# A Mamba scan whose products go head by head instead of chunk by chunk

## What was changed

The decay rows are spread by head: one product of 512 columns for each head instead of one of 128 columns for each chunk and head. The order of the outputs is by head too. The state products leave the sum: they take C unscaled and the states of two heads at once (128 rows), go to banks 6 and 7 after the spread rows there have been used, and VectorE multiplies them in the bank by the exponentials (384 columns) and adds them to the skip sum. For these exponentials the rows of two heads are spread into 64 partitions each, by two further products of 512 columns with a selector that ScalarE writes for each group. GpSimd's scaling of C goes.

```diff
-        ecs, cs = own_buf("ecs", [2, HG, LANES]), own_buf("cs", [2, HG, LANES])
+        ecs = own_buf("ecs", [2, TOK])
+        pair_pick = own_buf("pair_pick", [2, LANES], F32R)
...
-        def cumulated(e, s, c):
-
-            for r in range(HG):
-                last = e.matmul(bank[7 - c % 2][:, r * LANES:(r + 1) * LANES], pick[:, 4 * s + r:4 * s + r + 1].to_broadcast([LANES, LANES]), rows[:, c * LANES:(c + 1) * LANES], start=True, stop=True)
-            ssd_products.took(f"a{c}", last)
+        def cumulated(e, s, r):
+
+            ssd_products.took(f"a{r}", e.matmul(bk[7 - r % 2], pick[:, 4 * s + r:4 * s + r + 1].to_broadcast([LANES, LANES]), rows[:, :], start=True, stop=True))
+
+        def cumulated_pair(e, s, i):
+
+            ssd_products.took(f"w{i}", e.matmul(bk[7 - i], pair_pick[:, i], rows[:, :], start=True, stop=True))
...
-        def outputs(e, s, c):
-
-            for r in range(HG):
+        def outputs(e, s, r):
+
+            for c in range(CHUNKS):
                 o = bank[4 + r // 2][(r % 2) * HP:(r % 2 + 1) * HP, c * LANES:(c + 1) * LANES]
-                last = e.matmul(o, xdt[:, c, r], decays[:, c, r], start=True, stop=(c == 0))
-                if c:
-                    last = e.matmul(o, state[:, c - 1, r], cs[:, c % 2, r], start=False, stop=True)
-            ssd_products.took(f"y{c}", last)
+                last = e.matmul(o, xdt[:, c, r], decays[:, c, r], start=True, stop=True)
+            ssd_products.took(f"y{r}", last)
+
+        def from_states(e, s, i):
+
+            for c in range(1, CHUNKS):
+                cc = slice(c * LANES, (c + 1) * LANES)
+                last = e.matmul(bank[7 - i][:, cc], state[:, c - 1, 2 * i:2 * i + 2].rearrange("p r w -> p (r w)"), bct[:, s % 2, 1, cc], start=True, stop=True)
+            ssd_products.took(f"z{i}", last)
...
             elif k == 4:
                 e.wait_ge(ssd_normed.sem, ssd_normed.before("yg1", s))
                 ssd_products.took("n2", new_states(e, s, 2))
-                e.wait_ge(ssd_gaps.sem, ssd_gaps.at("m1", s))
-                e.wait_ge(ssd_exps.sem, ssd_exps.at("x1", s))
-                cumulated(e, s, 3)
+                for i in range(2):
+                    e.wait_ge(ssd_gaps.sem, ssd_gaps.at(f"m{2 + i}", s))
+                    e.wait_ge(ssd_exps.sem, ssd_exps.at("pp", s))
+                    cumulated_pair(e, s, i)
                 e.wait_ge(ssd_inputs.sem, ssd_inputs.at("cbm", s))
-                e.wait_ge(ssd_masked.sem, ssd_masked.at("M0", s))
-                outputs(e, s, 0)
-                e.wait_ge(ssd_masked.sem, ssd_masked.at("M1", s))
-                e.wait_ge(ssd_states.sem, ssd_states.at("S1", s))
-                e.wait_ge(ssd_c_decayed.sem, ssd_c_decayed.at("c1", s))
-                outputs(e, s, 1)
+                for r in (0, 1):
+                    e.wait_ge(ssd_masked.sem, ssd_masked.at(f"M{r}", s))
+                    outputs(e, s, r)
             else:
-                for c in (2, 3):
-                    e.wait_ge(ssd_masked.sem, ssd_masked.at(f"M{c}", s))
-                    e.wait_ge(ssd_states.sem, ssd_states.at(f"S{c}", s))
-                    e.wait_ge(ssd_c_decayed.sem, ssd_c_decayed.at(f"c{c}", s))
-                    outputs(e, s, c)
+                for r in (2, 3):
+                    e.wait_ge(ssd_masked.sem, ssd_masked.at(f"M{r}", s))
+                    outputs(e, s, r)
+                e.wait_ge(ssd_states.sem, ssd_states.at("S3", s))
+                for i in range(2):
+                    e.wait_ge(ssd_exps.sem, ssd_exps.at(f"x{i}", s))
+                    from_states(e, s, i)
...
@@ group_vector
             elif k == 4:
+                gaps(e, s, 2)
+                gaps(e, s, 3)
...
-                gaps(e, s, 2)
             elif k == 5:
-                gaps(e, s, 3)
...
@@ tail_vector
                 for i in range(2):
                     d0 = PC["d_skip"][0] + 2 * p + i
+                    later = slice(LANES, TOK)
+                    e.wait_ge(ssd_products.sem, ssd_products.at("y3", p))
                     ssd_skipped.took(f"ud{i}", e.scalar_tensor_tensor(uu[:, i], xt[:, p % 2, i], par[:, d0:d0 + 1], bk[4 + i], ALU.mult, ALU.add))
+                    e.wait_ge(ssd_products.sem, ssd_products.at(f"z{i}", p))
+                    e.wait_ge(ssd_exps.sem, ssd_exps.at(f"x{i}", p))
+                    ssd_skipped.took(f"di{i}", e.tensor_tensor(bank[7 - i][:, later], bank[7 - i][:, later], ecs[:, i, later], ALU.mult))
+                    ssd_skipped.next(e, p).took(f"ui{i}", e.tensor_tensor(uu[:, i, later], uu[:, i, later], bank[7 - i][:, later], ALU.add))
...
+        def state_exps(e, s, i):
+
+            e.wait_ge(ssd_skipped.sem, ssd_skipped.before(f"di{i}", s))
+            e.wait_ge(ssd_products.sem, ssd_products.at(f"w{i}", s))
+            ssd_exps.took(f"x{i}", e.activation(ecs[:, i], bk[7 - i], ACT.Exp))
...
+                ssd_exps.took("pp", e.activation(pair_pick.rearrange("p i (h w) -> p (i h) w", h=2), pick[:, 4 * s:4 * s + 4].bitcast(F32).unsqueeze(2).to_broadcast([LANES, HG, HP]), ACT.Copy))
...
@@ group_pool
-            elif k >= 4:
-                for c in ((1, 2) if k == 4 else (3,)):
...
-                    ssd_c_decayed.took(f"c{c}", e.tensor_tensor(cs[:, c % 2], ccol, ecs[:, c % 2], ALU.mult))
```

More of the change, by code:

```diff
@@ L1543, in program @@
         ssd_turned = Steps(sem("ssd_turned"), "tx0 tx1 tb")
-        ssd_products = Steps(sem("ssd_products"), "cb a0 a1 n1 a2 n2 a3 y0 y1 y2 y3")
+        ssd_products = Steps(sem("ssd_products"), "cb a0 a1 n1 a2 a3 n2 w0 w1 y0 y1 y2 y3 z0 z1")
         ssd_sums = Steps(sem("ssd_sums"), "sum")
@@ L1550, in program @@
         ssd_masked = Steps(sem("ssd_masked"), "M0 M1 M2 M3")
-        ssd_skipped = Steps(sem("ssd_skipped"), "ud0 ud1")
+        ssd_skipped = Steps(sem("ssd_skipped"), "ud0 di0 ui0 ud1 di1 ui1")
         ssd_normed = Steps(sem("ssd_normed"), "rg yg0 yg1")
         ssd_b_kept = Steps(sem("ssd_b_kept"), "bt")
-        ssd_exps = Steps(sem("ssd_exps"), "e0 e1 x1 e2 x2 e3 x3")
+        ssd_exps = Steps(sem("ssd_exps"), "pp e0 e1 e2 e3 x0 x1")
         ssd_squares = Steps(sem("ssd_squares"), "q0 q1")
@@ L1559, in program @@
         ssd_weighted = Steps(sem("ssd_weighted"), "xw")
-        ssd_c_decayed = Steps(sem("ssd_c_decayed"), "c1 c2 c3")
         ssd_gated = Steps(sem("ssd_gated"), "uz0 uz1")
@@ L1659, in group_tensor @@
                     e.wait_ge(dt_steps.sem, dt_steps.at("z"))
-                e.wait_ge(ssd_skipped.sem, ssd_skipped.before("ud1", s))
+                e.wait_ge(ssd_skipped.sem, ssd_skipped.before("ui1", s))
                 b, c_ = bct[:, s % 2, 0], bct[:, s % 2, 1]
@@ L1675, in group_tensor @@
                     e.wait_ge(rows_ready, 1)
-                e.wait_ge(ssd_gaps.sem, ssd_gaps.before("m2", s))
-                e.wait_ge(ssd_exps.sem, ssd_exps.before("x2", s))
+                e.wait_ge(ssd_skipped.sem, ssd_skipped.before("ui1", s))
                 cumulated(e, s, 0)
-                e.wait_ge(ssd_gaps.sem, ssd_gaps.before("m3", s))
-                e.wait_ge(ssd_exps.sem, ssd_exps.before("x3", s))
                 e.wait_ge(ssd_roots.sem, ssd_roots.before("sd", s))
@@ L1688, in group_tensor @@
                 ssd_products.took("n1", new_states(e, s, 1))
-                e.wait_ge(ssd_gaps.sem, ssd_gaps.at("m0", s))
-                cumulated(e, s, 2)
+                for r in (2, 3):
+                    e.wait_ge(ssd_gaps.sem, ssd_gaps.at(f"m{r - 2}", s))
+                    cumulated(e, s, r)
             elif k == 4:
@@ L1693, in group_tensor @@
                 ssd_products.took("n2", new_states(e, s, 2))
-                e.wait_ge(ssd_gaps.sem, ssd_gaps.at("m1", s))
-                e.wait_ge(ssd_exps.sem, ssd_exps.at("x1", s))
-                cumulated(e, s, 3)
+                for i in range(2):
+                    e.wait_ge(ssd_gaps.sem, ssd_gaps.at(f"m{2 + i}", s))
+                    e.wait_ge(ssd_exps.sem, ssd_exps.at("pp", s))
+                    cumulated_pair(e, s, i)
                 e.wait_ge(ssd_inputs.sem, ssd_inputs.at("cbm", s))
-                e.wait_ge(ssd_masked.sem, ssd_masked.at("M0", s))
-                outputs(e, s, 0)
-                e.wait_ge(ssd_masked.sem, ssd_masked.at("M1", s))
-                e.wait_ge(ssd_states.sem, ssd_states.at("S1", s))
-                e.wait_ge(ssd_c_decayed.sem, ssd_c_decayed.at("c1", s))
-                outputs(e, s, 1)
-            else:
-                for c in (2, 3):
-                    e.wait_ge(ssd_masked.sem, ssd_masked.at(f"M{c}", s))
-                    e.wait_ge(ssd_states.sem, ssd_states.at(f"S{c}", s))
-                    e.wait_ge(ssd_c_decayed.sem, ssd_c_decayed.at(f"c{c}", s))
-                    outputs(e, s, c)
+                for r in (0, 1):
+                    e.wait_ge(ssd_masked.sem, ssd_masked.at(f"M{r}", s))
+                    outputs(e, s, r)
+            else:
+                for r in (2, 3):
```

(44 more changed lines are left out.)

## The program it belongs to

```python
def step(state, inp):                                    # one chunk of tokens
    x_c, a_c, b_c, c_c = inp                             # x_c: dt-scaled input, a_c: log decay
    acs = jnp.cumsum(a_c, axis=1)
    seg = acs[:, :, None] - acs[:, None, :]
    decay = jnp.exp(jnp.where(causal, seg, -jnp.inf))
    cb = jnp.einsum("blgn,bsgn->blsg", c_c, b_c)
    y_diag = jnp.einsum("blsgr,bsgrp->blgrp", cb[..., None] * decay, x_c)
    y_off = jnp.einsum("blgn,bgrpn->blgrp", c_c, state) * jnp.exp(acs)[..., None]
    to_end = jnp.exp(acs[:, -1:] - acs)
    new_state = (state * jnp.exp(acs[:, -1])[..., None, None]
                 + jnp.einsum("blgn,blgrp->bgrpn", b_c, x_c * to_end[..., None]))
    return new_state, y_diag + y_off
...
y = y + d_skip * xs                                      # then gated by silu(z), normed by group, projected
```

## The kernel as it stood

| | |
|---|---|
| time, median of 3 runs | 1965.65 us (1965.1 to 1967.33) |
| profiled execution: its time, its span | 1965.32 us, 1963.5 us |
| granted TensorE clock | 0.998 of full speed |
| busy over the span: TensorE, VectorE, ScalarE, GpSimd | 97%, 63%, 47%, 20% |
| busy from 1300 to 1600 us (six stretches of 50 us added): TensorE, VectorE | 299.8 us, 232.1 us |
| VectorE's `gaps` (128x512), mean of one, 1270 to 1640 us | 680 ns |
| GpSimd's C scaled by decays (128x512), 24 of them | 32.4 us, 1350 ns each |

### Its profile

One profiled execution on the slowest core, in us unless ns is written; L12 is line 12 of the kernel. 1 busy time (PEld: TensorE's weight loads), 2 busy tenths in 40 slices (PEclk: granted clock), 3 DMA queues, 4 the chain that ended last, 5 costly groups with the idle time before them and its releaser, 6 DMA issues.

```text
span 1963.5 us, 26966 instructions
## 1 busy us (share of the span) xinstructions
PE 1902.3 (97%) x9396; PEld 1532.6 (78%) x9396; DVE 1234.2 (63%) x1797; ACT 923.7 (47%) x1563; POOL 384.4 (20%) x252
## 2 busy tenths in 40 slices
PE   5999999999999999999999999999999999999997
PEld 3778788888888666788888887788888887777776
DVE  8954443343459787543343459888768866778763
ACT  4864432232335576532232334455555553466662
POOL 6942100000045000200000045033323325000002
PEclk9999999999999999999999999999999999999999
DMA  5213333333333211233333333222222222222222
GB/s 206 47 31 127 96 96 96 96 96 96 97 97 96 66 44 44 86 96 96 96 96 96 97 96 96 76 76 76 66 85 76 76 72 84 81 65 66 74 65 75
DMA packets 54522, 166.98 MB, mean 85 GB/s; under 512 B 13216, under 2 KB 13344, under 8 KB 53920
## 3 DMA queue, kind: packets, MB, share of 16 engines
q1 hardware_dynamic: 54432, 165.78, 27.9%
HBM read 161.30 MB, written 2.10 MB: 83 GB/s over the span
## 4 chain that ended last, share of the span: by engine, by line
PE 74%; DVE 14%; ACT 6%; issue 3%; DMA 1%; DVEq 0%; ACTq 0%; SPq 0%
PE bank L183 14%; PE bank L185 14%; PE bank L184 14%; PE bank L1581 4%; PE bank L1583 4%; PE bank L1582 4%; PE bank L2209 2%; PE bank L2211 2%; PE bank L2210 2%; ACT Sm L1396 1%; PE bank L1597 1%; DVE w_lo L203 1%; PE bank L1599 1%; PE bank L1598 1%; ACT w_hi L195 1%
## 5 line engine op out<-in xcount | busy, mean ns | idle before, releaser
L203 DVE TENSOR_TENSOR w_lo<-raw,w_hi 128x1024 fp32r<-128x1024 f32 x286 | 367.3, 1284 | 435.9 <-ACT w_hi L195 433.9
L195 ACT ACTIVATE w_hi<-raw 128x1024 fp32r<-128x1024 f32 x289 | 305.4, 1057 | 384.6 <-DMA raw<-in_w_dram 384.5
L183 PE MATMUL bank<-x1h,w_hi 128*128 128x512 f32 x680 | 266.1, 391 | 1.2 <-DVE x1l L218 1.2
L185 PE MATMUL bank<-x1h,w_lo 128*128 128x512 f32 x680 | 264.6, 389 | 0.0
L184 PE MATMUL bank<-x1l,w_hi 128*128 128x512 f32 x680 | 264.5, 389 | 0.0
L183 PE MATMUL bank<-x0h,w_hi 128*128 128x512 f32 x640 | 250.3, 391 | 0.0
L185 PE MATMUL bank<-x0h,w_lo 128*128 128x512 f32 x640 | 249.0, 389 | 0.0
L184 PE MATMUL bank<-x0l,w_hi 128*128 128x512 f32 x640 | 249.0, 389 | 0.0
L232 POOL TENSOR_TENSOR sq<-h 128x512 f32 (+1 forms) x46 | 60.5, 1316 | 762.1 <-DVEq L974 659.7
L1581 PE MATMUL bank<-x1h,w_hi 128*128 128x512 f32 x384 | 153.7, 400 | 0.6 <-DVE w_lo L203 0.3
L183 PEld LDWEIGHTS bank<-x1h,w_hi 128*128 128x128 f32 x680 | 127.7, 188 | 28.8 <-DVE x1l L218 1.6
(11 more groups left out here) (426 smaller groups left out, 3616.7 us busy)
## 6 DMA issues: line engine op xcount, KB each, us to landing
raw<-in_w_dram SPq DMA_DIRECT2D x289, 512.0 KB, 3.5
h<-in_xT_dram SPq DMA_DIRECT2D x1, 2048.0 KB, 12.8
Ur<-in_xu_dram SPq DMA_DIRECT2D x8, 256.0 KB, 2.6
out_dram<-h SPq DMA_DIRECT2D x8, 256.0 KB, 2.2
const<-in_const_dram SPq DMA_DIRECT2D x1, 1028.0 KB, 14.0
B_st<-in_B_dram SPq DMA_DIRECT2D x1, 1024.0 KB, 7.4
C_st<-in_C_dram SPq DMA_DIRECT2D x1, 1024.0 KB, 14.8
p_in<-in_pT_dram SPq DMA_DIRECT2D x1, 1024.0 KB, 4.7
```

The costliest lines, as they stand in the source:

```text
L183: e.matmul(b, w_hi[:, w, k], xh[:, k], start=(k == 0), stop=False)
L185: last = e.matmul(b, w_lo[:, w, k], xh[:, k], start=False, stop=(k == KT - 1))
L195: e.activation(w_hi[:, z], raw[:, z], ACT.Copy).then_inc(hi_split, 1)
L203: e.tensor_tensor(w_lo[:, z], raw[:, z], w_hi[:, z].bitcast(F32), ALU.subtract).then_inc(w_split, 1)
```

## Timing with the edit

The kernel needs nearly the same time, 0.2% more.

The kernel got slower: 1970.32 us (1968.75 to 1971.57, 12 runs) against 1965.65 us, a ratio of 1.002 (95% interval 1.0012 to 1.0028), or 4.7 us. The profiled execution took 1970.35 us, with a span of 1968.6 us.

What follows compares the result with a forecast made beforehand. The prediction took TensorE's own instructions to bound the kernel where the change acts. Savings of 0.46 us (spread) and 0.09 us (outputs) made 0.55 us a group, 4.4 us over eight groups: 1961.4 us, within 1957.5 to 1969.0 us.

Steps and rivals of the forecast that it cites:

- That TensorE sets the end and the others don't: From 1300 to 1600 us TensorE is busy 299.8 of 300 us; other engines count only if it begins to wait.
- VectorE's new operations: Four operations of 384 columns per group on VectorE, estimated at 2.2 us, within its idle time.
- That the halves overlap with four products in a row for one half as they do with two in a row in the attention's output: In the sixteen output products of a group, both array halves were expected to overlap, so one costs 0.11 us.
- The other side that was named, halves that take turns (1973 us): Group outputs: without overlap each of sixteen costs 0.205 us, a group gets 1.0 us longer; slower had chance 0.20.
- The spread of the decay rows in six products of 512 columns instead of sixteen of 128, 0.46 us less a group: TensorE's spread in each group: sixteen small products cost about 1.84 us, six large ones 1.38 us.
- the price of a large against four small ones: In the spread, a product of 512 columns holds TensorE 0.23 us, one of 128 columns 0.115 us.
- The outputs and state products, 0.09 us less a group: TensorE's products per group: twenty-eight into 64 rows cost 3.08 us; sixteen of them plus six into 128 rows cost 2.99 us.
- The sum, 0.55 us a group or 4.4 us: Spread and output savings on TensorE together, 0.55 us a group, 4.4 us over eight groups.

## Review

### Why the prediction was wrong

The main cause: the changed kernel issues four output products in a row for the same half of TensorE's array, and then four for the other half, and in such runs the halves work side by side only for a part of the time. Eight products held TensorE for 1.51 us; issued in alternation they held it for 1.02 us and the kernel took 1962.23 us instead of 1970.32. That is 0.97 us a group, 7.8 us for the eight groups of the layer. In the kernel before, the same run length alone, made by another order of heads and nothing else, cost 6.9 us.

- That TensorE sets the end and the others don't: right. After the change it waits for none of the new steps. VectorE's new operations, the last two lines here, cost what was estimated (2.2 us a group; behind the count stand busy us and the mean ns of one):

```profile
L1822 DVE SCALAR_TENSOR_TENSOR cv<-pre,par,cv 128x512 f32<-128x512 f32 x56 | 47.1, 841 | 4.5 <-ACT cv L1980 3.5
...
L1881 DVE TENSOR_TENSOR bank<-bank,ecs 128x384 f32<-128x384 f32 x16 | 9.0, 561 | 0.3
...
L1882 DVE TENSOR_TENSOR uu<-uu,bank 128x384 f32<-128x384 f32 x16 | 8.9, 554 | 0.6
```

Yet VectorE's busy time did not grow (1234.2 us before, 1233.6 after), because other operations of it got shorter, such as the first line's, which in the kernel before is:

```profile
L1818 DVE SCALAR_TENSOR_TENSOR cv<-pre,par,cv 128x512 f32<-128x512 f32 x54 | 51.9, 961 | 4.5 <-ACT cv L1971 3.5
```

It took 841 or 842 ns in the four kernels traced without GpSimd's scaling of C, and 960 or 961 in the two with it. The forecast gave the loss of these GpSimd products no price; that they are the cause was not tried alone.

- That the halves overlap with four products in a row for one half as they do with two in a row in the attention's output: this is the step that failed. The attention's run of two was true for two: with the outputs issued two by two the kernel took 1962.10 us, as fast as with strict alternation. With four, the second half's first matmul started only when three of the first half's eight were still waiting. The prediction drew the line from one run length to another without a row for the longer.
- The other side that was named, halves that take turns (1973 us): right in kind, too strong in size. It priced the sixteen output products of a group at 0.205 us each, 3.28 us. They took 3.02 us with their edges, 0.97 us more than in alternation, since the two halves do overlap where one run meets the next.
- The spread of the decay rows in six products of 512 columns instead of sixteen of 128, 0.46 us less a group: too large. In the two traces the spreads went from 2.18 to 1.95 us, 0.23 us less, and the units behind them start quicker, by another 0.1 us (their first product holds TensorE for 0.23 us behind a large spread and for 0.28 behind a small one). With the large products cut into small ones again the kernel took 9.9 us more, so the price of a large against four small ones was right within a seventh. What the sum left out are the edges, where the spread meets the products around it: two large ones held TensorE for 0.55 to 0.75 us, not 0.46, and four small ones for up to 0.67, not 0.46.
- The outputs and state products, 0.09 us less a group: about right where the order allows it. In alternation they took 1.02 + 1.03 + 1.36 = 3.41 us against 1.51 + 1.95 = 3.46 before.
- The sum, 0.55 us a group or 4.4 us (the forecast time is 4.2 us below the kernel before): with the outputs in alternation the whole change is 3.9 us faster than before. That this comes so near is in part luck. A group got 0.42 us shorter, 3.4 us in all, and about 1 us came from two waits of TensorE for VectorE that the kernel before had and that no sum held.

The Trainium skill, "TensorE: Matmul & The Clock Gate", section "The mechanism", says that matmuls start and end strictly in program order, and that weight loads are what is drawn ahead. The trace differs in the starts. In the kernel before, each head's input product (L1639) is followed in the program by its state product (L1641), but the trace has both matmuls of two heads' input products first, and the state products 0.27 us later:

```profile
1422.01 0.45 PE L1639 MATMUL bank<-decays,xdt 128*64 128x128 f32 x4
1422.28 0.39 PE L1641 MATMUL bank<-cs,state 128*64 128x128 f32 x4
```

The second head's matmul in the idle half went past three matmuls of the first. By strict program order such runs of two could not have overlapped fully; by what the traces show they can, and runs of four cannot.

Left open: the state products for two heads and VectorE's scaling were not tried alone.

### What to carry to other kernels

Small products that fill only one half of the array (here of 128 columns, two matmuls each) should be issued so that the halves alternate every one or two products; a loop nest turned round for another reason can undo that while every product keeps its size. When a forecast rests on an overlap, look for a row with the same run length, not just the same shapes. A gain and a loss can stand behind a time that hardly moves: here a change that is 3.9 us faster lay under an order that cost 8 us.

### What the runs showed of the hardware

Matmuls for one half of TensorE's array start ahead of matmuls for the other half that come earlier in the program, but in the stretches looked at here never past more than three waiting ones. Eight products took 1.02 us in alternation, 1.07 us with runs of two products (four matmuls), where the overlap is nearly full, and 1.51 us with runs of four (eight matmuls), where it is partial. Runs of three products were not tried, so whether three is the bound in general is open.
